# Hybrid encoder step on 8 cores: block sums of x moved from GpSimd to VectorE, and two low halves of tokens 512 to 1023 in a place of their own

## The chip, the cores and the metric

One Trainium2 chip, all 8 cores, one launch. Each core runs the same program on its own inputs and no core waits for another. The time is that of the slowest core, in microseconds on the device. The profile is that of one execution, and its page shows the slowest core, core 2 of 0 to 7; cores 0 to 3 are one die, 4 to 7 the other.

## The reference, cut to what matters

```python
h = rmsnorm(x, norm_g)                                   # x: 2048 prompt tokens x 1024 channels, and samples
proj = einsum('btd,de->bte', h, w_in)
pu, pg, q, k, v, ag, fl, cb, cc, cx, cgate = split(proj)
k = rmsnorm(k.reshape(B, T, 8, 64), k_norm_g)            # keys of ALL tokens: 1024 channels in, 512 out
...                                                      # attention, pooling and short convolution branches
x_out = x + einsum('bte,ed->btd', mixed, w_out)
```

Every core needs the keys of all 2048 tokens. The first quarter of the program is that one product, keys = x times wk, a 2048 x 1024 by 1024 x 512 matrix product in single precision, and the change lies there.

## The kernel before, in words

**Three matmuls for one.** A single precision product is made of three matmuls (L1637 to L1639): each operand is cut into a rounded high half and a low half, the remainder, and high x high, high x low and low x high are summed in a PSUM bank. ScalarE makes the high halves (`part_high_made` L975, `t_high` L990), VectorE the low ones by a subtraction (`part_low_made` L1252, `t_low` L1272). The low half of a block normally overwrites the block itself, "in place", so whoever still reads the raw block must be done first.

**Seven products for eight.** The tokens go in four passes, h = 0 to 3, of 512 tokens. In a pass x is a 2 x 2 matrix of blocks x11, x12, x21, x22 (256 tokens by 512 channels; first index the token half, second the channel half) and wk a 2 x 2 matrix w11, w12, w21, w22 (512 channels by 256 outputs). Pass 0 (`DIRECT`) makes the eight block products as they stand. Passes 1 to 3 (`SEVEN`) make seven, with block sums:

```python
SEVEN = (("x11", "w11", 0), ("x12", "w21", 0), ("s2", "t2", 1), ("s1", "t1", 2), ("s3", "t3", 1), ("x22", "t4", 3),
         ("s4", "w22", 2))
```

s1 = x21 + x22, s2 = s1 - x11, s3 = x11 - x21, s4 = x12 - s2, and in the same manner t1 = w12 - w11, t2 = w22 - t1, t3 = w22 - w12, t4 = w21 - t2, made once. A product is two units (o = 0 and 1, 128 outputs each) of 12 matmuls. TensorE goes through them in the order of the tuple, pass after pass, `product` holding the waits.

**Who makes the sums.** GpSimd applies the norm gain to the raw weights (L834), makes t1 and t3 (L857, L859), then s3 of pass 1, then `s1_made` (L842) and `s3_made` (L849) for passes 2 and 3; after that it has nothing until the token scales of the value stage. VectorE makes t2 and t4 (`turned_sum` L1266), s1 of pass 1 (L1323), s2 and s4 of every pass (`s2_made` L1280, `s4_made` L1286), all low halves and the output sums (`u2_made` L1294, `u3_made` L1298, `c_out` L1305).

**Order.** Each engine's queue is written out by hand and runs in order. VectorE around the start of pass 1: t2, s1, t4, s2, s4, low x11, low x12, low t2, low s2, low t1, low s1, low t3, low s3. Low x11 waits there for s3 and s2 of its pass, low x12 for s4, because they read the raw blocks that the low halves overwrite. In pass h VectorE, after u3 and the first two `c_out`, makes s2 and s4 of pass h + 1 and low x11 of pass h + 1, then two more `c_out`, low x12, low s2. ScalarE around the start of pass 1: high s1, high t1, two outputs of pass 0 (L1000), high t2, high s2, two outputs of pass 0, high t3, and then `p1_out` (L1006), which copies the bank of x11 times w11 out. `product` lets TensorE begin x12 times w21 of a pass, which adds onto the same bank, only when that copy is done:

```python
if i == 1:
    pe.wait_ge(by_act, act_before(h) + 1 + o)
```

**Loads.** SyncE issues every load, in order. For pass h of 2 and 3: it waits for s1 and s3 of pass h - 1 and loads x21, waits for the product with x22 of pass h - 2 and loads x22, waits for x11 and x12 times w of pass h - 1 and loads x11 and x12, then two rows for the token norms.

Of the kernel before, what the change touches and what calls it, by code (L numbers as in the profile page):

```python
# [239 lines left out]
def encoder_layer(nc, xg0, xg, xe, xr, xt, st, et, wk, wv, ws, wo, gain, gq, gk, bf, order, mask, smask, inv_cnt, inv_w,  # L240
                  pool_w, scale_p, conv_w, ck, cv, clf, past_u, past_z,
                  y_out, k_out, v_out, vs_out, lf_out, lfs_out, u_out, us_out, z_out, zs_out):
    with ExitStack() as ctx:
# [98 lines left out]
        for i, n in enumerate(W_TURNED):  # L342
            if n[0] == "t":
                w_raw[n] = at(w_at[i], f"{n}_raw", [P, 2, KH, P])
        w_lo["w12"] = at(WVH + SLOT, "w12_lo", [P, 2, KH, P], F32R)
# [172 lines left out]
        def part_low(n, h):  # L518
            if h == 0 and n in first_lo:
                return first_lo[n]  # L520
            return part_lo[n, h % 2 if len(x_at[n]) > 1 else 0]
# [107 lines left out]
        def _(sp):  # L629
# [69 lines left out]
            for h in range(2, ND):  # L699
# [5 lines left out]
                sp.wait_ge(k_mm, unit(h - 1, "x11"))  # L705
                load_part("x11", h)
                sp.wait_ge(k_mm, unit(h - 1, "x12"))
                load_part("x12", h)
# [95 lines left out]
        def _(pool):  # L804
# [33 lines left out]
            def s1_made(h):  # L838
                part_loaded(pool, "x21", h)
                part_loaded(pool, "x22", h)  # L840
                pool.wait_ge(k_mm, unit(h - 1, "s1"))
                pool.tensor_tensor(part_src("s1", h)[:, :, :], part_src("x21", h)[:, :, :], part_src("x22", h)[:, :, :],  # L842
                                   ALU.add).then_inc(s_made["s1"], 1)

            def s3_made(h):
                part_loaded(pool, "x11", h)
                if h > 1:
                    pool.wait_ge(k_mm, unit(h - 1, "s3"))
                pool.tensor_tensor(part_src("s3", h)[:, :, :], part_src("x11", h)[:, :, :], part_src("x21", h)[:, :, :],  # L849
                                   ALU.subtract).then_inc(s_made["s3"], 1)  # L850

# [9 lines left out]
            s3_made(1)  # L861
            for h in range(2, ND):
                s1_made(h)
                s3_made(h)
# [341 lines left out]
        def _(dve):  # L1206
# [34 lines left out]
            def part_low_made(n, h, cs=(0, 1)):  # L1241

                for c, ks in enumerate(cuts(n, h)):
                    if c in cs:
                        dve.wait_ge(part_h[n], part_count(n, h, 2 * c + 1))
                        if n == "x11" and h:
                            dve.wait_ge(s_made["s3"], h)
                        if h and n in ("x11", "s1"):
                            dve.wait_ge(s_made["s2"], h)
                        if h and n in ("x12", "s2"):  # L1250
# [18 lines left out]
            def t_low(n):  # L1269
# [3 lines left out]
                                  ALU.subtract).then_inc(t_l, 1)  # L1273

# [25 lines left out]
            def c_out(h, o, i, j, group, u, name, made):  # L1300
# [23 lines left out]
                              ALU.add).then_inc(s_made["s1"], 1)  # L1324
            dve.wait_ge(t24_made, 1)
            turned_sum("t4", "w21", "t2")
            s2_made(1)
            s4_made(1)
# [738 lines left out]
```

## Time and profile before

| what | us |
|---|---|
| median of 3 runs | 425.36 |
| lowest and highest of the 3 | 408.64, 451.95 |
| the profiled execution, its own time | 414.57 |
| its span on the slowest core (core 2) | 413.1 |
| its span on the fastest core (core 7) | 402.9 |

The span is from the first to the last instruction of a core; 1.5 us of the execution lie outside it. Times inside a trace are counted from the start of the span.

### The profile page before, as it was taken

What the parts mean: (1) busy time and instruction counts of PE and PEld (TensorE: products, weight loads), DVE (VectorE), ACT (ScalarE), POOL (GpSimd) and SP (SyncE); (2) the same over time, 40 slices, a digit from 0 to 9 for tenths busy, and PEclk for the clock granted to TensorE, in tenths of its full rate; (3) what the DMA queues carried; (4) which work ended last, traced back from release to release, by engine and by line L of the source; (5) the groups of instructions that cost most, each with busy time, mean ns of one, the idle gap of its engine ahead of it and who ended that gap; (6) DMA issues with size and microseconds to landing.
All of it is one profiled execution on the core that took longest, in us unless ns stands there. A gap on an engine that the chain in (4) does not pass through costs nothing.

```text
span 413.1 us, 9324 instructions; the slowest of 8 cores (402.9 to 413.1 us)
## 1 busy us (share of the span) xinstructions
PE 389.2 (94%) x3233; PEld 354.7 (86%) x3233; DVE 246.1 (60%) x479; ACT 221.3 (54%) x441; POOL 96.7 (23%) x100
## 2 busy tenths in 40 slices
PE   0798899999999999999999999989899999999997
PEld 0798899999998999999999996768688888988875
DVE  1669978497723033434524436762797998976833
ACT  3635745476355667764833313365895895660400
POOL 1485040400112213521233440885000000000000
PEclk9988988888889999899999989986999999999999
DMA  6887725414497467541401464640642161208003
GB/s 127 250 232 223 235 69 127 136 54 157 157 314 249 116 210 241 160 144 52 158 0 47 138 221 110 199 159 6 205 122 91 46 208 50 103 21 196 1 2 108
DMA packets 22941, 56.22 MB, mean 136 GB/s; under 512 B 5048, under 2 KB 11864, under 8 KB 21616
## 3 DMA queue, kind: packets, MB, share of 16 engines
q1 hardware_dynamic: 22896, 55.63, 44.4%
q8 instruction: 27, 0.44, 0.4%
q14 instruction: 18, 0.15, 0.2%
HBM read 53.34 MB, written 2.27 MB: 135 GB/s over the span
## 4 chain that ended last, share of the span: by engine, by line
PE 86%; DMA 4%; issue 4%; ACT 2%; DVE 2%; POOL 2%; SPq 0%; DVEq 0%; ACTq 0%; POOLq 0%
PE banks L1637 20%; PE banks L1639 19%; PE banks L1638 19%; PE banks L1942 7%; PE banks L1879 6%; PE banks L1931 4%; DMA w_raw<-wk 4%; PE banks L1667 1%; PE banks L1674 1%; ACT t L1199 1%; PE banks L1818 1%; POOL w_raw L834 1%; PE banks L1907 1%; PE banks L1740 1%; PE banks L1684 1%
## 5 line engine op out<-in xcount | busy, mean ns | idle before, releaser
L1637 PE MATMUL banks<-wv_hi,x_hi 128*128 128x260 f32 (+1 forms) x272 | 79.8, 293 | 0.0
L1639 PE MATMUL banks<-wv_hi,x_lo 128*128 128x260 f32 (+1 forms) x272 | 78.5, 288 | 0.0
L1638 PE MATMUL banks<-wv_lo,x_hi 128*128 128x260 f32 (+1 forms) x272 | 78.4, 288 | 0.0
L1199 ACT ACTIVATE t<-banks,neg_f,rk 128x256 f32<-128x256 f32 (+7 forms) x128 | 49.3, 479 | 24.2 <-PE banks L1881 20.9
L1637 PEld LDWEIGHTS banks<-wv_hi,x_hi 128*128 128x128 f32 (+1 forms) x272 | 51.9, 191 | 3.7 <-issue 3.3
L1639 PEld LDWEIGHTS banks<-wv_hi,x_lo 128*128 128x128 f32 (+1 forms) x272 | 51.8, 191 | 0.4
L1638 PEld LDWEIGHTS banks<-wv_lo,x_hi 128*128 128x128 f32 (+1 forms) x272 | 51.8, 191 | 0.4
L1637 PE MATMUL banks<-e_hi,slab_hi 128*128 128x272 f32 (+2 forms) x160 | 51.0, 319 | 0.0
L1639 PE MATMUL banks<-e_hi,slab_lo 128*128 128x272 f32 (+2 forms) x160 | 49.1, 307 | 0.0
L1638 PE MATMUL banks<-e_lo,slab_hi 128*128 128x272 f32 (+2 forms) x160 | 48.9, 306 | 0.0
L818 POOL TENSOR_TENSOR rk<-rk,neg_half 128x16 f32<-128x16 f32 x8 | 23.2, 2902 | 50.9 <-DVE rk L1233 50.9
L1031 ACT ACTIVATE v_raw<-banks,r_x 128x260 f32<-128x260 f32 x32 | 15.1, 472 | 36.7 <-PE banks L1639 36.7
L1637 PEld LDWEIGHTS banks<-e_hi,slab_hi 128*128 128x128 f32 x160 | 31.9, 199 | 3.2 <-issue 2.6
L1213 DVE SCALAR_TENSOR_TENSOR x_lo<-x_raw,g_in,x_hi 128x256 fp32r<-128x256 f32 (+1 forms) x64 | 26.3, 483 | 13.4 <-ACT x_hi L950 13.4
L1879 PE MATMUL banks<-q_n,k_raw 64*128 64x256 f32 (+7 forms) x256 | 30.1, 350 | 2.8 <-ACT t L1199 2.8
L1638 PEld LDWEIGHTS banks<-e_lo,slab_hi 128*128 128x128 f32 x160 | 32.0, 200 | 0.0
L1639 PEld LDWEIGHTS banks<-e_hi,slab_lo 128*128 128x128 f32 x160 | 31.7, 198 | 0.0
L1942 PE MATMUL banks<-mix_raw,slab_raw 128*128 128x272 f32 x128 | 31.1, 403 | 0.0
L1371 DVE TENSOR_TENSOR slab_lo<-slab_raw,slab_hi 128x1024 fp32r<-128x1024 f32 x20 | 24.8, 1249 | 9.9 <-ACT slab_hi L1037 9.6
L1233 DVE TENSOR_SCALAR rk<-banks,ez_x 128x8 f32<-128x8 f32 x16 | 2.9, 222 | 44.3 <-PE banks L1684 44.1
L1942 PEld LDWEIGHTS banks<-mix_raw,slab_raw 128*128 128x128 f32 x128 | 24.6, 194 | 5.4 <-issue 0.3
L1879 PEld LDWEIGHTS banks<-q_n,k_raw 64*128 64x128 f32 x256 | 20.0, 193 | 9.3 <-issue 6.8
(248 smaller groups left out, 946.4 us busy)
## 6 DMA issues: line engine op xcount, KB each, us to landing
slab_raw<-ws SPq DMA_DIRECT2D x20, 512.0 KB, 4.4
x_row<-xt SPq DMA_DIRECT2D x16, 512.0 KB, 4.8
x_raw<-xg SPq DMA_DIRECT2D x7, 1024.0 KB, 5.6
x_raw<-xg SPq DMA_DIRECT2D x13, 512.0 KB, 5.7
slab_raw<-wo SPq DMA_DIRECT2D x8, 512.0 KB, 6.0
w_raw<-wk SPq DMA_DIRECT2D x8, 256.0 KB, 6.4
cached<-ck SPq DMA_DIRECT2D x2, 1024.0 KB, 6.4
cached<-cv SPq DMA_DIRECT2D x2, 1024.0 KB, 6.8
```

The source lines that it names most:

```text
L818: return pool.tensor_tensor(dst, src, neg_half[0:src.shape[0], 0:src.shape[1]], ALU.pow)
L834: pool.tensor_tensor(w_raw[n][:, o, :, :], w_raw[n][:, o, :, :], g_in[:, KH * i:KH * i + KH].rearrange("p (k n) -> p k n", n=1).to_broadca ...
L1031: act.activation(dst, banks[0:rows, v_bank(v_before(g) + n), 0:VH], ACT.Copy, scale=r_x[0:rows, i:i + 1]).then_inc(v_taken, 1)
L1199: done = score_out(p, f, a, lambda out, src, h, j: act.activation(out, src, ACT.Identity, bias=neg_f[:, h // 4, j, h % 4:h % 4 + 1], scale ...
L1213: dve.scalar_tensor_tensor(low_x(g, k)[:, 0:W], x_raw[b][:, k, 0:W], g_in[:, k:k + 1], x_hi[b][:, k, 0:W].bitcast(F32), ALU.mult, ALU.subt ...
L1371: dve.tensor_tensor(slab_lo[b][:, :], slab_raw[b][:, :], slab_hi[b][:, :].bitcast(F32), ALU.subtract).then_inc(slab_l, 1)
L1637: pe.matmul(out, hi, rhi, start=first, stop=False, skip_group_check=onto)
L1638: pe.matmul(out, hi, rlo, start=False, stop=False, skip_group_check=onto)
L1639: return pe.matmul(out, lo, rhi, start=False, stop=last, skip_group_check=onto)
L1879: pe.matmul(out, k_raw[rows, p, P * j:P * j + P], q_n[rows, p, OWN * f:NOWN], start=True, stop=False)
L1931: mm = pe.matmul(banks[HD * a:HD * a + HD, 4, OWN * f:NOWN], v_raw[:, h // 4, j, vcols], cut(t[p % 2], a, f)[:, j % FT, :], start=(j == 0) ...
L1942: mm = pe.matmul(banks[:, slab_bank(n), 0:OS], slab_raw[buf(n)][:, P * e:P * e + P], mix_raw[:, e, :], start=(i == 0), stop=(i == KT - 1))
```

## The change

For tokens 512 to 1023 (pass 1) the low halves of x11 and x12 get places of their own, where the raw w11 and w12 lay, so low x11 no longer waits for s3 and s2, nor low x12 for s4; it waits for t1 (low x11) and t1 and t3 (low x12), which are the last readers of w11 and w12. VectorE's order at pass 1 becomes t2, s1, low x11, s2, low x12, s4, t4, low t2 and on as before. For passes 2 and 3 (tokens from 1024 on) VectorE makes s1 and s3 as well, with s1, s2, s3, s4 in this order ahead of low x11; GpSimd keeps s3 of pass 1 alone. SyncE waits in addition for s2 of the pass before ahead of x11, and for s4 ahead of x12.

```diff
+        second_lo = {"x11": at(KRAW + 4096, "x11_lo_second", [P, KH, GROUP], F32R),
+                     "x12": at(KRAW + 12288, "x12_lo_second", [P, KH, GROUP], F32R)}
...
         def part_low(n, h):
             if h == 0 and n in first_lo:
                 return first_lo[n]
+            if h == 1 and n in second_lo:
+                return second_lo[n]
...
                 sp.wait_ge(k_mm, unit(h - 1, "x11"))
+                sp.wait_ge(s_made["s2"], h - 1)
                 load_part("x11", h)
                 sp.wait_ge(k_mm, unit(h - 1, "x12"))
+                sp.wait_ge(s_made["s4"], h - 1)
                 load_part("x12", h)
...
-            s3_made(1)
-            for h in range(2, ND):
-                s1_made(h)
-                s3_made(h)
+            part_loaded(pool, "x11", 1)
+            pool.tensor_tensor(part_src("s3", 1)[:, :, :], part_src("x11", 1)[:, :, :], part_src("x21", 1)[:, :, :],
+                               ALU.subtract).then_inc(s_made["s3"], 1)
...
-                        if n == "x11" and h:
+                        if h == 1 and n in second_lo:
+                            dve.wait_ge(t13_made, 1 if n == "x11" else 2)
+                        if n == "x11" and h > 1:
                             dve.wait_ge(s_made["s3"], h)
-                        if h and n in ("x11", "s1"):
+                        if h > 1 and n == "x11" or h and n == "s1":
                             dve.wait_ge(s_made["s2"], h)
-                        if h and n in ("x12", "s2"):
+                        if h > 1 and n == "x12" or h and n == "s2":
                             dve.wait_ge(s_made["s4"], h)
...
+            def s1_made(h):
+                part_loaded(dve, "x21", h)
+                part_loaded(dve, "x22", h)
+                dve.wait_ge(k_mm, unit(h - 1, "s1"))
+                dve.tensor_tensor(part_src("s1", h)[:, :, :], part_src("x21", h)[:, :, :], part_src("x22", h)[:, :, :],
+                                   ALU.add).then_inc(s_made["s1"], 1)
+
+            def s3_made(h):
+                part_loaded(dve, "x11", h)
+                if h > 1:
+                    dve.wait_ge(k_mm, unit(h - 1, "s3"))
+                dve.tensor_tensor(part_src("s3", h)[:, :, :], part_src("x11", h)[:, :, :], part_src("x21", h)[:, :, :],
+                                   ALU.subtract).then_inc(s_made["s3"], 1)
...
+            part_low_made("x11", 1)
+            s2_made(1)
+            part_low_made("x12", 1)
+            s4_made(1)
             dve.wait_ge(t24_made, 1)
             turned_sum("t4", "w21", "t2")
-            s2_made(1)
-            s4_made(1)
-            part_low_made("x11", 1)
-            part_low_made("x12", 1)
             t_low("t2")
...
                 if h + 1 < ND:
+                    s1_made(h + 1)
                     s2_made(h + 1)
+                    s3_made(h + 1)
                     s4_made(h + 1)
                     part_low_made("x11", h + 1)
```

## Rows read from the trace of the kernel before

**Rows 1.** The page: span, TensorE's busy share, shares of the chain by engine.
```profile
span 413.1 us, 9324 instructions; the slowest of 8 cores (402.9 to 413.1 us)
...
PE 389.2 (94%) x3233; PEld 354.7 (86%) x3233; DVE 246.1 (60%) x479; ACT 221.3 (54%) x441; POOL 96.7 (23%) x100
...
PE 86%; DMA 4%; issue 4%; ACT 2%; DVE 2%; POOL 2%; SPq 0%; DVEq 0%; ACTq 0%; POOLq 0%
```

**Rows 2.** Spans and mean granted clock of the slowest and fastest core.
```profile
core 2: 413.1 us, clock 0.928
...
core 7: 402.9 us, clock 0.971
```

**Rows 3.** Timeline of TensorE, core 2: start, us, instruction, idle before and releaser.
```profile
39.54 0.30 PE L1639 MATMUL banks<-x_hi,w_lo 128*128 128x256 f32 x1
42.82 0.36 PE L1637 MATMUL banks<-x_hi,w_hi 128*128 128x256 f32 x1 [2.98 <-DVE x_lo L1252]
...
48.57 0.28 PE L1637 MATMUL banks<-s_hi,t_hi 128*128 128x256 f32 x1
...
57.71 0.30 PE L1637 MATMUL banks<-x_hi,t_hi 128*128 128x256 f32 x1
...
60.91 0.30 PE L1637 MATMUL banks<-s_hi,w_hi 128*128 128x256 f32 x1
...
64.17 0.39 PE L1637 MATMUL banks<-x_hi,w_hi 128*128 128x256 f32 x1
```

**Rows 4.** Timeline of VectorE, core 2, ahead of pass 1.
```profile
34.47 3.40 DVE L1323 TENSOR_TENSOR s_raw<-x_raw,x_raw 128x1024 f32<-128x1024 f32 x1
37.79 1.21 DVE L1266 TENSOR_TENSOR t_raw<-w_raw,t_raw 128x1024 f32<-128x1024 f32 x1
38.93 1.21 DVE L1280 TENSOR_TENSOR s_raw<-s_raw,x_raw 128x1024 f32<-128x1024 f32 x1
...
41.46 2.35 DVE L1252 TENSOR_TENSOR x_lo<-x_raw,x_hi 128x1024 fp32r<-128x1024 f32 x2
...
44.87 1.22 DVE L1252 TENSOR_TENSOR s_lo<-s_raw,s_hi 128x1024 fp32r<-128x1024 f32 x1
```

**Rows 5.** Timeline of ScalarE, core 2: high t3 and the first copy L1006.
```profile
42.83 1.08 ACT L990 ACTIVATE t_hi<-t_raw 128x1024 fp32r<-128x1024 f32 x1
44.57 0.39 ACT L1006 ACTIVATE p<-banks 128x256 f32<-128x256 f32 x1 [0.66 <-PE banks L1639]
```

**Rows 6.** Timeline of GpSimd, core 2: s3 of passes 1 and 2.
```profile
33.42 3.37 POOL L849 TENSOR_TENSOR s_raw<-x_raw,x_raw 128x1024 f32<-128x1024 f32 x1
...
58.02 2.38 POOL L849 TENSOR_TENSOR s_raw<-x_raw,x_raw 128x1024 f32<-128x1024 f32 x1 [0.81 <-PE banks L1639]
```

**Rows 7.** Timeline of VectorE, core 2, within pass 1, making ready pass 2.
```profile
58.33 0.75 DVE L1305 TENSOR_TENSOR k_raw<-banks,u 128x256 f32<-128x256 f32 x2
58.99 2.50 DVE L1280 TENSOR_TENSOR s_raw<-s_raw,x_raw 128x1024 f32<-128x1024 f32 x1
61.66 1.23 DVE L1286 TENSOR_TENSOR s_raw<-x_raw,s_raw 128x1024 f32<-128x1024 f32 x1 [0.17 <-DVE s_raw L1280]
62.80 1.22 DVE L1252 TENSOR_TENSOR x_lo<-x_raw,x_hi 128x1024 fp32r<-128x1024 f32 x1
```

**Rows 8.** Timeline of TensorE, core 7: starts of pass 1 and pass 3.
```profile
42.62 0.53 PE L1637 MATMUL banks<-x_hi,w_hi 128*128 128x256 f32 x1 [3.24 <-DVE x_lo L1252]
...
49.90 0.28 PE L1637 MATMUL banks<-s_hi,t_hi 128*128 128x256 f32 x1
...
86.57 0.35 PE L1637 MATMUL banks<-x_hi,w_hi 128*128 128x256 f32 x1 [0.67 <-DVE x_lo L1252]
```

**Rows 9.** Busy time by stretch of core 2, then core 7; the third number from the end is the granted clock.
```profile
44.00:48.00 4.00, 4.00 (x37) 4.00 (x36) 4.00 (x4) 2.40 (x4) 0.00 (x0) 1.00 0.89 269
...
56.00:60.00 4.00, 4.00 (x33) 4.00 (x32) 2.44 (x5) 1.06 (x1) 3.19 (x2) 0.81 0.47 131
...
44.00:48.00 4.00, 4.00 (x28) 4.00 (x27) 4.00 (x4) 1.05 (x3) 0.00 (x0) 0.74 0.82 247
```

More of the change, by code:

```diff
@@ L836, in gain @@
                                        ALU.mult).then_inc(w_gained, 1)
[L838 to L850, printed above, removed]
             gain("w11")
```

## The prediction, made before the changed kernel was run

> **What bounds the kernel now.** The page comes first: TensorE is busy 94% of the span and carries 86% of the chain that ended last, so the end moves only when TensorE's idle time or its clock moves [rows 1]. Then the cores: core 2 is the slowest, at a mean granted clock of 0.928, and core 7 ends 10.2 us sooner at 0.971 with the same program [rows 2]. The difference between them is clock, so "the time" here is core 2's, and the terms have to be worked out there. The change touches the key stage alone, up to some 110 us; the waits of TensorE there are few, and after the first loads one stands out. In TensorE's timeline pass 0 issues its last matmul at 39.54, and the first matmul of pass 1 (x11 times w11) starts at 42.82 after 2.98 us of idle time that low x11 on VectorE ended [rows 3]. VectorE's timeline shows why it is late: s1 ends at 37.87, and t4, s2 and s4 stand ahead of the two low halves that start at 41.46 [rows 4]. That idle time is what the first half of the change is about. The second view to read is the start of pass 2, since the second half of the change adds work ahead of it: there x22 times t4 begins at 57.71 and s4 times w22 at 60.91, so a product takes 3.20 us, s4 times w22 would end at 64.11, and pass 2 starts at 64.17 [rows 3]. Low x11 of pass 2 ends on VectorE at 64.02 [rows 7], and from its end to the matmul it takes 0.15 us (low x11 of pass 1, the first of two in 41.46 to 43.81, ends at some 42.67, the matmul starts at 42.82). So pass 2 starts just as its low x11 is there: it has no slack at all. On core 7, with the full clock there, pass 3 already waits 0.67 us for it [rows 8].
>
> **Part 1: low halves in their own place, pass 1.** Removed are the waits of low x11 for s2 and s3 and of low x12 for s4; no instruction is added, five change places on VectorE's queue. s1 still ends at 37.87, since it is drawn out to 3.40 us by s3 of pass 1 on GpSimd (33.42 to 36.79), which stays there [rows 4, 6]. Low x11 takes the place of t4: 37.79 to 39.00, and with the 0.15 us it allows a matmul at 39.15. Pass 0's last matmul is issued at 39.54 and the pitch is 3.20/24 = 0.133, so TensorE goes on at 39.67 without a pause. The new wait for t1 and t3 costs nothing: GpSimd had both done before it started s3 at 33.42. Low x12 ends around 41.3, s4 and t4 follow, and the five together end when they ended before (43.8), so low t2 and low s2 stay where they are; low s2 ends at 46.09 [rows 4].
>
> So 3.15 us (42.82 less 39.67) are free at first, but what is late next? x12 times w21 may begin only when ScalarE has copied x11 times w11 out (L1006). ScalarE's queue has high t3 ahead of that copy, at 42.83, and none of its work up to there waited for TensorE in pass 1, so that instruction doesn't get earlier. Its successor can start some 0.95 us later (an estimate: 1.08 less the overlap of some 0.1 by which neighbours on an engine overlap in the VectorE rows), takes 0.39 and ends at 44.2 [rows 5]; with 0.15 us x12 times w21 starts at 44.3. x11 times w11 is done at 39.67 + 3.20 = 42.87. So a new pause of 1.45 us stands one product further on. From 44.3 four products at 3.20 us bring x22 times t4 to 57.1, where it was 57.71: a gain of 0.6 us, not 3.
>
> Here the clock matters. After the long pause core 2 ran at a granted 1.00 between 44 and 48, at 0.81 again between 56 and 60 [rows 9]. The five products from 42.82 to 57.71 took 14.89 us where five times 3.20 are 16.0: the pause gave 1.1 us back. Whether a pause of 1.45 us brings that back too, the trace of core 2 doesn't show. If it does, x22 times t4 starts at 56.0 and the gain is 1.7; if not, 0.6.
>
> The rule that speaks against filling the pause stands in the Trainium skill, TensorE: Matmul & The Clock Gate, section Seeing it yourself: a current limiter lowers the clock of a whole die while its cores run dense matmuls, and holds it while that load lasts. By that rule TensorE stays at the low granted clock where the pause goes, and the sum below would be 415.9 by it and 414.8 without it; the level of 0.81 in core 2's rows agrees with the 13/16 that the page gives.
>
> **Part 2: s1 and s3 of passes 2 and 3 on VectorE.** GpSimd loses four instructions of 2.4 us that nothing queued behind needed. VectorE gets, in each of two passes, two of 128x1024 between `c_out` and low x11. Such an instruction takes 1.21 us alone and 3.40 behind a running one of GpSimd [rows 4]; GpSimd is then idle, so I take 1.21, or 1.14 from start to start (37.79 to 38.93). What is given back: s2 of pass 2 takes 2.50 instead of 1.21, since it waits for s3 on GpSimd, 58.02 to 60.40 [rows 6, 7]; that is 1.29 less. The 0.17 us of a wait for the instruction just before stands between s1 and s2 instead of between s2 and s4. Sum: 1.14 + 1.14 - 1.29 = 0.99 us by which low x11 is later against the products. Bounds: below, -0.1 (if the moved s1 fell into idle time; but `c_out` ends at 59.08 and s2 starts at 58.99, the queue is full); above, 2.3 (nothing given back).
>
> Low x11 had no slack, so the whole 0.99 us falls on TensorE, at the start of pass 2 and again of pass 3: 2.0 us. Behind it nothing is late: low x12 follows within 2 us and is needed 3.2 us after, low s2 another product later. High s1 and high s3 on ScalarE come later by 3 and 0.3 us, within time in which ScalarE idled before s2; the square of a row and SyncE's next loads behind it come as much later, and what they load is first read by s1 of pass 3, most of a pass after. SyncE's new waits, for s2 and s4 of the pass before, stand behind its waits for the products with x11 and x12 of that pass, which start after both are made, so they hold nothing up; the sums of pass 2 that it waits for ahead of x21 of pass 3 come 2.3 us later (s3 at 62.7 for 60.4), with the same spare time.
>
> **Sum.** Core 2: 2.0 lost, 0.6 to 1.7 gained, so 0.3 to 1.4 longer; I take the middle, 0.8 (a pause half as long may give half of it back). 414.57 + 0.8 = 415.4 us for an execution like the profiled one. After the key stage TensorE carries the chain and the shift passes through. The median of the runs shown, 425.36, lies 10.8 above this execution and the lowest 408.64 some 6 below; the runs of one kernel thus differ by more than every term here, as core 2 and core 7 do by clock. A difference of under 2% (8.3 us) is about what a measurement of this kernel cannot tell from no change.
>
> **The rivals.**
> - *The pauses of passes 2 and 3 don't appear* (faster a little): if TensorE reaches pass 2 later than I say, or s1 and s3 find a hole in VectorE's queue, only the gain of part 1 is left, 0.6 to 1.7: 413.4. For it: VectorE is busy 60% of the span. Against it: low x11 ends 0.15 us before the matmul [rows 3, 7]. A core like 7 could gain more: after its 3.24 us pause the granted clock was 0.74 between 44 and 48, that is, it had fallen towards 1.2 GHz, and x11 and x12 took 7.28 us (42.62 to 49.90) where core 2 took 5.75 [rows 3, 8, 9]; a shorter pause may spare these 1.5 us. But core 7 is not the one that ends last.
> - *The clock falls in the new pauses* (slower): the same fall, now behind the pauses at the start of passes 2 and 3 and on the slowest core. Price 1.5 us each, so 415.4 + 3.0 = 418.4. It decides from the point where the clock falls in these pauses too, as it did on core 7 in the long one. Against it: core 2 ran at 1.00 after 2.98 us, and core 7's 0.67 us before pass 3 is followed by a matmul of 0.35 us where the one after the long pause took 0.53 [rows 8].
> - *The change doesn't do what it says at pass 1:* the copy on ScalarE holds x12 up by the whole 3 us, because high t3 or high s2 comes later. Then nothing is gained and 2.0 lost: 416.6. Against it: s2 keeps its place in time.
>
> **How the numbers follow.** 0.55 for the forecast (414.9 to 416.0), 0.2 for the first rival, 0.12 for the fall of the clock, 0.08 for no gain, 0.05 for something else. All of these lie within 2% of the time before; only an unlike clock of whole executions carries it beyond, for which I leave 0.06 on each side. For the range of the time itself that clock is the larger unknown: from the lowest run with the best sum (408.64 - 3.6, part 1's 3.15 whole and more) to the median run with the clock falling (425.36 + 3.8), 405 to 429.
>
> **What would show it.** Right: TensorE runs on at the end of pass 0 with no wait for low x11; a wait of 1 to 1.7 us for ScalarE's L1006 ahead of x12 times w21; waits of about 1 us for low x11 at the start of passes 2 and 3 (1.6 where the clock is full); s2 of passes 2 and 3 at 1.21 us; no GpSimd work between 37 us and the token scales. Wrong: no pause ahead of x12 (then 1.5 us more are gained), no pauses at passes 2 and 3, or cores whose clock falls there.

## The result, and the profile after

The changed kernel took 427.69 us in the median of 4 runs (426.4 to 433.19), the kernel before 418.83 beside it (4 runs, 408.64 to 451.95): a ratio of 1.042, with a 95% interval of 1.0218 to 1.0621. It is slower, where no change that can be measured was forecast. Medians here are over all executions and ratios over the fast ones (no die over 1% longer than the other at a lower clock, no execution over 1.5% above the fastest), and even those are not free of a lowered clock: each execution of the changed kernel has at least one pair of cores (0 and 1, 2 and 3, 4 and 5, 6 and 7) at a mean granted clock under 0.93, and that is what had to be explained.

The page of the profiled execution: span, TensorE's share, the granted clock in 40 slices, the chain by engine.

```profile
span 426.4 us, 9327 instructions; the slowest of 8 cores (406.0 to 426.4 us)
...
PE 395.4 (93%) x3233; PEld 360.0 (84%) x3233; DVE 249.2 (58%) x483; ACT 221.3 (52%) x441; POOL 86.7 (20%) x96
...
PEclk9999999888888888888889969889999999999899
...
PE 77%; DMA 9%; issue 6%; DVE 6%; ACT 1%; SPq 0%; DVEq 0%; ACTq 0%
```

Instructions went as the diff says: four left GpSimd (96 for 100) and came to VectorE (483 for 479) [rows 1]. TensorE's busy time grew by 6.2 us with the same 3233 matmuls, so they ran at a lower clock, and the line of the clock shows where: 8 in one block from the 8th slice to the 21st. The cores, with span and mean granted clock:

```profile
core 0: 411.2 us, clock 0.971
core 1: 406.0 us, clock 0.975
core 2: 426.4 us, clock 0.910
core 3: 419.2 us, clock 0.917
core 4: 415.9 us, clock 0.953
core 5: 424.9 us, clock 0.941
core 6: 415.6 us, clock 0.924
core 7: 418.9 us, clock 0.920
```

Cores 2 and 3, and 6 and 7, agree with each other within 0.01 and not with the rest of their die. The waits, which the prediction was about, come next. TensorE's timeline, core 2, the starts in the key stage that answer to [rows 3]:

```profile
40.73 0.35 PE L1646 MATMUL banks<-x_hi,w_hi 128*128 128x256 f32 x1 [0.99 <-DVE x_lo_second L1245]
...
46.01 0.36 PE L1646 MATMUL banks<-x_hi,w_hi 128*128 128x256 f32 x1 [2.20 <-ACT p L997]
...
65.53 0.35 PE L1646 MATMUL banks<-x_hi,w_hi 128*128 128x256 f32 x1 [1.64 <-DVE x_lo L1245]
...
88.87 0.39 PE L1646 MATMUL banks<-x_hi,w_hi 128*128 128x256 f32 x1 [1.31 <-DVE x_lo L1245]
```

VectorE's timeline on the same core, low x11 of pass 1 and the queue ahead of pass 2, which answer to [rows 4, 7]:

```profile
36.03 3.42 DVE L1330 TENSOR_TENSOR s_raw<-x_raw,x_raw 128x1024 f32<-128x1024 f32 x1
39.38 1.21 DVE L1245 TENSOR_TENSOR x_lo_second<-x_raw,x_hi 128x1024 fp32r<-128x1024 f32 x1
...
58.64 0.74 DVE L1312 TENSOR_TENSOR k_raw<-banks,u 128x256 f32<-128x256 f32 x2
59.30 1.21 DVE L1272 TENSOR_TENSOR s_raw<-x_raw,x_raw 128x1024 f32<-128x1024 f32 x1
60.76 1.23 DVE L1287 TENSOR_TENSOR s_raw<-s_raw,x_raw 128x1024 f32<-128x1024 f32 x1 [0.24 <-DVE s_raw L1272]
61.90 1.22 DVE L1279 TENSOR_TENSOR s_raw<-x_raw,x_raw 128x1024 f32<-128x1024 f32 x1
63.03 1.22 DVE L1293 TENSOR_TENSOR s_raw<-x_raw,s_raw 128x1024 f32<-128x1024 f32 x1
64.17 1.22 DVE L1245 TENSOR_TENSOR x_lo<-x_raw,x_hi 128x1024 fp32r<-128x1024 f32 x1
```

ScalarE's timeline, high t3 and the copies of x11 times w11, which answer to [rows 5]:

```profile
44.41 1.07 ACT L981 ACTIVATE t_hi<-t_raw 128x1024 fp32r<-128x1024 f32 x1
45.36 0.67 ACT L997 ACTIVATE p<-banks 128x256 f32<-128x256 f32 x2
```

In this execution s1 of pass 1 begins 1.56 us later than in the one of before (36.03 for 34.47), and everything of pass 1 with it; times are compared with that taken off. The waits are the ones forecast. Now the clock. Busy time by stretch on core 6, then on core 3; the third number from the end of a row is the granted clock:

```profile
core 6 of [0, 1, 2, 3, 4, 5, 6, 7], span 415.6 us
...
44.00:47.00 3.00, 2.20 (x18) 2.23 (x19) 2.98 (x3) 3.00 (x6) 0.00 (x0) 1.00 1.01 347
...
49.00:55.00 6.00, 6.00 (x47) 6.00 (x46) 5.99 (x7) 2.96 (x4) 0.00 (x0) 0.81 0.37 101
...
200.00:207.00 7.00, 7.00 (x54) 7.00 (x54) 0.36 (x2) 4.57 (x9) 2.13 (x1) 0.81 0.50 115
208.00:215.00 7.00, 7.00 (x60) 6.82 (x57) 5.30 (x11) 6.19 (x15) 0.00 (x0) 0.98 0.54 163
...
core 3 of [0, 1, 2, 3, 4, 5, 6, 7], span 419.2 us
...
45.00:48.00 3.00, 2.90 (x14) 2.93 (x15) 3.00 (x4) 3.00 (x5) 0.00 (x0) 0.52 0.94 232
49.00:55.00 6.00, 6.00 (x53) 6.00 (x53) 6.00 (x7) 1.88 (x4) 0.00 (x0) 1.00 0.62 190
...
72.00:80.00 8.00, 8.00 (x62) 8.00 (x61) 2.79 (x5) 3.16 (x4) 0.00 (x0) 0.81 0.38 105
...
230.00:240.00 10.00, 10.00 (x84) 9.96 (x83) 2.73 (x8) 3.22 (x6) 4.18 (x7) 1.00 0.32 92
```

Both waited 2.2 us for the copy. Core 6 goes on at 1.00, and from 49 us it is granted 0.81 until some 209, 160 us on end. Core 3 falls to 0.52 (1.2 GHz) right behind the same wait, is back at 1.00 from 49, and gets its 0.81 only behind the next wait, from 71 to 229. In between the clock is flat at 0.81 whatever stage runs. So most of the time went into two stretches of some 160 us, on cores 2 and 3 and on 6 and 7, not into the waits themselves. The second slowest core, 5 with 424.9 us, has no such stretch: it and core 4 are at 0.81 from 372 us to the end, but for falls to 1.2 GHz in between, and it waits 6.6 us for the last weights. A lowering as late as that stands in most profiles below, the kernel before's too; no wait of TensorE of 0.5 us or more stands in the 9 us ahead of it on cores 4 and 5 here.

### The profile page after: what moved, and what is told of

Same layout as the page of the kernel before. It is cut to its first block, busy times and chain, and to the rows that moved or that the text cites. A ratio compares the mean times of both kernels' runs of the same rounds, so it can differ in the third digit from the quotient of the medians.

```text
span 426.4 us, 9327 instructions; the slowest of 8 cores (406.0 to 426.4 us)
## 1 busy us (share of the span) xinstructions
PE 395.4 (93%) x3233; PEld 360.0 (84%) x3233; DVE 249.2 (58%) x483; ACT 221.3 (52%) x441; POOL 86.7 (20%) x96
## 4 chain that ended last, share of the span: by engine, by line
PE 77%; DMA 9%; issue 6%; DVE 6%; ACT 1%; SPq 0%; DVEq 0%; ACTq 0%
PE banks L1646 19%; PE banks L1647 17%; PE banks L1648 17%; PE banks L1888 6%; PE banks L1951 5%; PE banks L1940 4%; DMA slab_raw<-wo 3%; DMA x_first<-xg 2%; DMA x_raw<-xg 2%; DMA w_raw<-wk 2%; PE banks L1683 1%; PE banks L1676 1%; ACT t L1190 1%; PE banks L1827 1%; DVE x_lo L1245 1%
## 5 line engine op out<-in xcount | busy, mean ns | idle before, releaser
L1646 PE MATMUL banks<-wv_hi,x_hi 128*128 128x260 f32 (+1 forms) x272 | 83.7, 308 | 0.0
L1647 PE MATMUL banks<-wv_lo,x_hi 128*128 128x260 f32 (+1 forms) x272 | 82.2, 302 | 0.0
L1648 PE MATMUL banks<-wv_hi,x_lo 128*128 128x260 f32 (+1 forms) x272 | 82.2, 302 | 0.0
L1646 PEld LDWEIGHTS banks<-wv_hi,x_hi 128*128 128x128 f32 (+1 forms) x272 | 57.0, 210 | 4.5 <-issue 4.0
L1647 PEld LDWEIGHTS banks<-wv_lo,x_hi 128*128 128x128 f32 (+1 forms) x272 | 57.1, 210 | 0.5
L1648 PEld LDWEIGHTS banks<-wv_hi,x_lo 128*128 128x128 f32 (+1 forms) x272 | 57.1, 210 | 0.5
L1951 PE MATMUL banks<-mix_raw,slab_raw 128*128 128x272 f32 x128 | 32.0, 411 | 2.4 <-DMA slab_raw<-wo 2.4
L1888 PE MATMUL banks<-q_n,k_raw 64*128 64x256 f32 (+7 forms) x256 | 28.9, 340 | 3.0 <-ACT t L1190 2.9
L941 ACT ACTIVATE x_hi<-x_raw,g_in 128x256 fp32r<-128x256 f32 (+1 forms) x64 | 26.5, 498 | 3.3 <-DMA x_raw<-xg 3.3
```

The lines of the kernel that those rows point to most:

```text
L941: act.activation(x_hi[b][:, k, 0:W], x_raw[b][:, k, 0:W], ACT.Copy, scale=g_in[:, k:k + 1]).then_inc(x_hi_done, 1)
L1646: pe.matmul(out, hi, rhi, start=first, stop=False, skip_group_check=onto)
L1647: pe.matmul(out, hi, rlo, start=False, stop=False, skip_group_check=onto)
L1648: return pe.matmul(out, lo, rhi, start=False, stop=last, skip_group_check=onto)
L1888: pe.matmul(out, k_raw[rows, p, P * j:P * j + P], q_n[rows, p, OWN * f:NOWN], start=True, stop=False)
L1951: mm = pe.matmul(banks[:, slab_bank(n), 0:OS], slab_raw[buf(n)][:, P * e:P * e + P], mix_raw[:, e, :], start=(i == 0), stop=(i == KT - 1))
```

## The experiments

The expectations name their theories by letters: A and B in the first four experiments, P and E from then on; their "158 us" is the length of a stretch to a few us. Below, "stretch" is one of these long ones at 0.81, and "low pairs" are pairs of which both cores had a mean clock under 0.93, counted over all executions of a kernel. In the runs of the kernel before that went beside the experiments there are 23 low pairs of 224; the changed kernel's first 4 runs have 6 of 16. The experiments were run in four sets, each on another chip and with the kernel before beside it (4 of 44, 4 of 44, 11 of 68 and 4 of 68 low pairs): first the four up to the sums alone; then the sums with short waits, the short and the long wait, and both fetched ahead; then the pause just under the short one, the copy made later, and the pauses taken out; then the last one. Counts compare best within a set.

**The kernel before against itself.**

```diff
(no line changed)
```

> The kernel before, once more against itself. Theory A (the clock that the chip grants to pairs of cores varies from execution to execution, whatever the kernel): the runs spread over more than 10 us again, those cores whose mean granted clock is 0.985 or more end at 402 to 404 us, those at 0.91 at 419 to 427, and the ratio to itself may miss 1 by 2 to 4%. Theory B (the changed kernel itself brings the low clock on): runs of 408 to 415 here, clear of those of the changed kernel, ratio within 1% of 1.

Measured: 426.93 us (8 runs, 414.8 to 436.21), where the kernel before beside it took 415.0 (11 runs, 409.32 to 426.33). Two copies of one program thus came out 2.9% apart, with low pairs in 9 of 32 and in 4 of 44. So low pairs belong to the kernel before too, their share wanders from one set of runs to another, and a single median is weak proof here. In its profile no core had a stretch (cores 0 and 1 were at 0.81 from 369 us on, to the end), and all of them fell to about half clock between 40 and 50 us, behind a wait for low x11. At full clock that wait is 4.66 to 4.68 us on six cores where core 2 of the first profile, at 0.81 in pass 0, had 2.98 [rows 3]:

```profile
43.68 0.55 PE L1637 MATMUL banks<-x_hi,w_hi 128*128 128x256 f32 x1 [4.67 <-DVE x_lo L1252]
```

**The changed kernel again.**

```diff
(no line of the changed kernel changed)
```

> The changed kernel once more. Theory A: its ratio comes nearer to 1 than the 1.042 first measured (0.98 to 1.03), and its cores at a full clock end within 1 or 2 us of those of the kernel before at a full clock (402 to 405 us). Theory B: again 1.03 to 1.05, cores 2, 3, 6, 7 or other pairs at 0.91 in most runs.

Measured: 428.34 us (6 runs, 426.07 to 431.04), ratio 1.0417 (1.0318 to 1.0516; on record as unclear, not as slower), 11 low pairs of 24, at least one in each run. This is the number of theory B and not that of A. What the change costs without a low clock can be read here too: the cores with a mean clock of 0.983 or more have a median span of 402.9 us (13 cores), against 401.4 for those of the kernel before in the same series (35 cores). That is 1.5 us.

**Pass 1 alone.**

```diff
@@ pass 1, VectorE's queue and the places of low x11, x12: as in the change
@@ passes 2 and 3: GpSimd makes s1 and s3, as before
```

> Only the first part of the change: low x11 and x12 of pass 1 in their own place, sums of passes 2 and 3 on GpSimd as before. Both theories: the wait for low x11 at the start of pass 1 goes from 3 us to under 1, a wait of about 2 us for ScalarE's copy of x11 times w11 stands ahead of x12 times w21, and passes 2 and 3 begin as before (0 to 0.7 us late). Theory A: cores at the same clock end 1 to 2 us sooner than those of the kernel before. Theory B, if this part is what brings the low clock on (it removes the pause that all cores have together): ratio 1.03 to 1.05 here as well.

Measured: 424.44 us (8 runs, 413.13 to 447.72), 8 low pairs of 32. The waits of pass 1 are the changed kernel's (1.0 for low x11, 2.19 for the copy), those of passes 2 and 3 are 0.60 to 0.76. In the profile cores 0 and 1 have a stretch from 49 to 208, the others none. The count shows nothing here, since the kernel before against itself had 9 of 32 in the same set; what speaks for this half is where the stretch begins, right behind its new wait. The cores at 0.983 or more have a median of 399.0: at like clock this half gains 2.4 us, so the order of pass 1 is worth something and its median of time hides it.

**The sums alone.**

```diff
-            for h in range(2, ND):
-                s1_made(h)
-                s3_made(h)
@@ VectorE
+                    s1_made(h + 1)
                     s2_made(h + 1)
+                    s3_made(h + 1)
                     s4_made(h + 1)
```

> Only the second part: s1 and s3 of passes 2 and 3 on VectorE, pass 1 as before with its wait of 3 us. Both theories: passes 2 and 3 begin with a wait for low x11 of 1.0 us at the low clock and 1.6 at the full one, 0.99 us more each than before. Theory A: cores at the same clock end 2 us later than those of the kernel before, ratio 0.99 to 1.02. Theory B, if this part brings the low clock on: ratio 1.03 to 1.05.

Measured: 429.09 us (6 runs, 428.18 to 431.17), 11 low pairs of 24. Pass 1 waits 4.66 us on core 2, as before at full clock; pass 2 waits 1.64 to 1.69 at full clock. Cores 2 and 3, 6 and 7 have a stretch from 71 or 72 to 230 or 231. Cores 4 and 5 have one as well, but from 26 to 185, so it began in pass 0, which the change leaves alone; there both had waited for the low half of a weight (1.15 and 1.17 us) until 21. Core 2's wait, and core 4's stretch:

```profile
67.60 0.36 PE L1638 MATMUL banks<-x_hi,w_hi 128*128 128x256 f32 x1 [1.69 <-DVE x_lo L1237]
```

```profile
27.00:43.00 16.00, 13.33 (x100) 13.11 (x99) 11.81 (x7) 7.28 (x13) 10.22 (x5) 0.81 0.87 227
47.00:185.00 138.00, 135.73 (x1024) 130.72 (x1023) 72.16 (x152) 77.62 (x143) 18.73 (x15) 0.81 0.50 156
```

At like clock this half costs 3.0 us (404.4). Each half by itself thus shows stretches behind its own new wait; by the count only the sums stand clear of the kernel before. That left two theories: P, the length of TensorE's pauses, or E, the sums on another engine.

**The same sums on VectorE, with short waits.** Low x11 goes ahead of s4, which it does not read.

```diff
                     s1_made(h + 1)
                     s2_made(h + 1)
                     s3_made(h + 1)
-                    s4_made(h + 1)
                     part_low_made("x11", h + 1)
+                    s4_made(h + 1)
```

> The sums of passes 2 and 3 on VectorE as in the changed kernel, but low x11 is made ahead of s4, so that it is ready as early as in the kernel before; pass 1 as before. Theory P: no pause at passes 2 and 3 beyond those of the kernel before (0 to 0.7 us), pairs under 0.93 as rare as for it, cores at the full clock within 1 us of it, median 410 to 425. Theory E: a pair at the low clock in nearly every run, median 427 to 431.

Measured: 416.99 us (6 runs, 406.36 to 427.08), 2 low pairs of 24. The waits are 0.76 to 0.82 at pass 2 and 1.14 to 1.19 at pass 3; on core 0:

```profile
66.14 0.35 PE L1638 MATMUL banks<-x_hi,w_hi 128*128 128x256 f32 x1 [0.76 <-DVE x_lo L1237]
...
87.76 0.36 PE L1638 MATMUL banks<-x_hi,w_hi 128*128 128x256 f32 x1 [1.14 <-DVE x_lo L1237]
```

With the same engine and the same sums, shorter waits bring the low pairs down from 11 to 2 of 24 (the kernel before beside it has 4 of 44): where the sums are made is not the cause.

**Longer waits, with the sums on GpSimd.** One idle sum of 128x1024, its result overwritten by s4, ahead of s4 in passes 2 and 3 of the kernel before; three of them (`range(3)`) for the long pause.

```diff
                     s2_made(h + 1)
+                    dve.wait_ge(s_made["s2"], h + 1)
+                    for _ in range(1):
+                        steps.link(dve.tensor_tensor(part_src("s4", h + 1)[:, :, :], part_src("s1", h + 1)[:, :, :],
+                                                     part_src("s2", h + 1)[:, :, :], ALU.add))
                     s4_made(h + 1)
```

> The kernel before, sums on GpSimd as they were, with one more VectorE sum of 128x1024 (into a buffer overwritten right after) ahead of low x11 of passes 2 and 3, so that TensorE waits there some 1.3 to 2 us at the full clock, as in the changed kernel. Theory P (a pause of 1 to 2 us after which both cores of a pair go on at the full clock sends the pair to 0.81 for some 158 us; who makes the sums doesn't matter): as with the sums on VectorE, nearly every run has a pair at a mean clock under 0.93, median 427 to 431 us, stretches of 0.81 that begin at some 70 to 75 us or 90 to 95. Theory E (the engine that makes the sums, VectorE or GpSimd, brings the low clock on): no more pairs than for the kernel before, median some 415 to 425, cores at the full clock 2 to 3 us later than those of the kernel before.

> The same with three such sums, so that the pause is some 4 to 4.5 us long at passes 2 and 3. Theory P: the clock of every core falls to 1.2 GHz after these pauses, as after the 3 us pause of pass 1, and rises again some 5 us later; no stretch of 158 us at 0.81 begins there, so the slowest core is earlier than with the short pause although it waits longer: cores without such a stretch some 10 to 14 us later than those of the kernel before (412 to 418), few pairs under 0.92, median 415 to 425. If the length of the pause doesn't matter (any pause sends pairs to 0.81): median over 435.

The short pause missed theory P's numbers: 418.14 us (6 runs, 415.46 to 455.6), 3 low pairs of 24. Its waits are 2.00 to 2.06 at pass 2, a little longer than meant, and in its profile 6 of 8 cores fall to 1.2 GHz behind the first of them. No stretch follows, not on cores 6 and 7 either, which waited 2.04 and 2.00 us at pass 3 without a fall. The long one: 428.93 us, ratio 1.0403 (1.0308 to 1.0498), above its forecast, and not one low pair in 24. TensorE's timeline and the stretches of its core 2:

```profile
70.30 0.55 PE L1641 MATMUL banks<-x_hi,w_hi 128*128 128x256 f32 x1 [4.66 <-DVE x_lo L1252]
```

```profile
70.00:74.00 4.00, 3.70 (x17) 3.73 (x18) 4.00 (x8) 0.60 (x2) 0.00 (x0) 0.50 0.50 189
76.00:90.00 14.00, 14.00 (x121) 14.00 (x120) 6.54 (x10) 5.14 (x8) 4.78 (x2) 1.00 0.37 114
...
110.00:200.00 90.00, 90.00 (x765) 85.44 (x764) 38.73 (x117) 55.48 (x122) 22.38 (x17) 1.00 0.62 189
```

The first matmul takes 0.55 us and the clock is at 0.50 until some 75; from 110 to 200 it is 1.00 throughout. All eight cores do this behind both waits. So what these rows show it to pay is its two waits of 4.7 us and the matmuls at 1.2 GHz behind them. A pause in which the clock falls is dear, but no stretch follows it here; theory P had to be narrowed to pauses in which the clock does not fall.

**A pause just under the short one**, the narrowed theory's own test: 3 of the 4 slices of one idle sum.

```diff
@@ as for the short one, with
+                    steps.link(dve.tensor_tensor(part_src("s4", h + 1)[:, 0:3, :], part_src("s1", h + 1)[:, 0:3, :],
+                                                 part_src("s2", h + 1)[:, 0:3, :], ALU.add))
```

> The kernel before, sums on GpSimd, with three quarters of the extra VectorE sum ahead of low x11 of passes 2 and 3 (128x768 into a buffer overwritten right after), so that TensorE waits some 1.6 to 1.75 us there, as it does at pass 2 with the sums on VectorE, and less than the 2.0 us after which most clocks fell to 1.2 GHz. Theory P (a pause after which the clock has not fallen leads to the 158 us at 0.81): a third to a half of the cores under 0.93, median 426 to 431, stretches that begin at 70 to 75 us or 93 to 98. If something about VectorE's sums is needed as well: a tenth of the cores under 0.93, median 413 to 420.

Measured: 442.61 us (6 runs, 427.8 to 456.83), above its forecast, and 16 low pairs of 24, where the kernel before in the same series has 11 of 68. TensorE's timeline and the stretches of core 4:

```profile
66.60 0.35 PE L1641 MATMUL banks<-x_hi,w_hi 128*128 128x256 f32 x1 [1.74 <-DVE x_lo L1252]
```

```profile
67.00:69.00 2.00, 2.00 (x19) 2.00 (x18) 2.00 (x3) 1.28 (x2) 0.00 (x0) 1.00 0.73 197
72.00:80.00 8.00, 8.00 (x62) 8.00 (x62) 3.44 (x5) 2.17 (x3) 0.83 (x1) 0.81 0.60 158
...
200.00:229.00 29.00, 29.00 (x223) 27.71 (x222) 9.18 (x25) 16.08 (x32) 6.50 (x3) 0.81 0.25 74
231.00:240.00 9.00, 9.00 (x76) 8.96 (x75) 2.16 (x5) 2.21 (x5) 4.00 (x6) 1.00 0.24 77
```

A wait of 1.74 us, 1.00 right behind it, 0.81 from 72 to 230: the changed kernel's stretch, made in the kernel before by 0.96 us of idle work, with the sums still on GpSimd. It is also worse than the pause of 4.7 us (442.61 beside a kernel before of 422.25, against 428.93 beside 416.48). Not every core obeys. In this profile, that of the fastest of the six executions, cores 0 and 1 waited the same 1.74 and kept 1.00; in the other two pairs one core fell at pass 2; and behind pass 3, where the six cores other than 4 and 5 waited 1.74 to 1.78 without a fall, no stretch began.

**Both fetched ahead.** The changed kernel with low x11 ahead of s4 and the copies ahead of high t3.

```diff
-            t_high("t3")
             for o in range(2):
                 p1_out(1, o)
+            t_high("t3")
@@ and low x11 ahead of s4, as above
```

> The changed kernel with two changes of order: low x11 of passes 2 and 3 ahead of s4, and ScalarE's copies of x11 times w11 of pass 1 ahead of high t3. Theory P: the waits of 2.2 us at x12 times w21 and of 1.6 to 2 us at passes 2 and 3 go, a wait of up to 1 us for low x11 of pass 1 stays; fewer pairs at the low clock than in the changed kernel, cores at the full clock 3 to 4 us earlier than in it (398 to 400), median 405 to 420. Theory E: a pair at the low clock in nearly every run, median 423 to 428.

Measured: 425.52 us (6 runs, 420.43 to 434.8), ratio 1.0339 (1.0259 to 1.0419), 14 low pairs of 24: more, where fewer were expected. The waits were cut, not removed: 1.0 for low x11 and 1.26 for the copy on core 2, 0.44 to 1.36 later. In its profile no core falls at 45 to 50, and cores 0 to 5 have a stretch from 48 or 49 to 209. It differs from the sums with short waits, 2 of 24 in the same set, only in what belongs to pass 1 and in SyncE's two added waits: so here it is the order of pass 1 that brings the low pairs.

**The copy made later**, so that its wait is as long as the old one at low x11: two idle copies of high t3 on ScalarE.

```diff
+            act.wait_ge(t13_made, 2)
+            for _ in range(2):
+                steps.link(act.activation(w_hi["t3"][:, :, :, :], w_raw["t3"][:, :, :, :], ACT.Copy))
             t_high("t3")
@@ and low x11 ahead of s4, as above
```

> The changed kernel with low x11 of passes 2 and 3 ahead of s4, and with two more ScalarE copies (high t3 made three times) ahead of the copies of x11 times w11 in pass 1, so that TensorE waits some 4.1 us there in place of 2.2. Theory P: the clock falls to 1.2 GHz in every core there, no stretch of 158 us at 0.81 begins at 49 us, pairs under 0.93 as rare as in the kernel before, median 408 to 420: faster than the changed kernel (428) and than the order without this wait (425), though TensorE waits 2 to 3 us longer. If a pause only costs its own length: cores at the full clock at 402 to 404 and pairs at 0.9 as in the changed kernel, median 425 to 430.

Measured: 422.49 us (6 runs, 413.53 to 432.88), ratio 1.0107 (0.9826 to 1.0388), 4 low pairs of 24. The wait is 4.54 us on core 2, all cores fall between 45 and 54, and none has a stretch from 49. Two pairs in the profile have one that begins later (185 and 240 us); what begins these is not shown. Three microseconds more of waiting for the copy than with both ahead thus cost nothing that these runs can tell, and low pairs are 4 of 24 for 14 (on another chip; the kernel before beside it has 11 of 68). The median lies 2 us above the forecast.

**The pauses taken out by order alone.** The changed kernel with these orders changed: s3 of pass 1 on VectorE too, low x11 ahead of s1 of pass 1, u2 ahead of low t4, high t2 ahead, the copies ahead of high t3, s1 ahead of u3, low x11 ahead of s4.

```diff
@@ VectorE, pass 1
+            part_low_made("x11", 1)
             part_loaded(dve, "x21", 1)
...
-            part_low_made("x11", 1)
             s2_made(1)
@@ VectorE, passes 2 and 3
+                if h + 1 < ND:
+                    s1_made(h + 1)
                 for o in range(2):
                     u3_made(h, o)
```

> All waits of TensorE from the end of pass 0 to pass 3 taken out by order alone: at pass 1 low x11 ahead of s1, s3 on VectorE behind low s2, u2 ahead of low t4, ScalarE's copies of x11 times w11 ahead of high t3; in passes 2 and 3 s1 ahead of u3, low x11 ahead of s4. Cores at the full clock end 4 to 5 us sooner than those of the kernel before, at 395 to 397. Theory P in its narrow form (a pause is needed): few stretches at 0.81, median 398 to 412, the fastest of all. In its wide form (what is needed is that the clock doesn't fall to 1.2 GHz between the first matmuls and the dense passes, with or without a pause): stretches of 158 us from 49 us on in about half of the cores, as in the order with both ahead, median 418 to 424.

Measured: 410.77 us (14 runs, 409.05 to 425.34), ratio 0.9974 (0.9936 to 1.0013), 2 low pairs of 56 where the kernel before beside it has 11 of 68. The waits on core 2 are 0.46, 0.23, 0.84 and 0.65. On other cores the last of these, at pass 2 for the copy of that pass, which stood behind the square of a row on ScalarE, was up to 3.35 us; cores 0 and 1 waited 1.30 and 2.77 there without a fall and without a stretch. At like clock the gain over the kernel before is 2.6 us (398.6 for 401.2), where 4 to 5 were forecast.

**The copies of passes 2 and 3 earlier as well.** They leave their old place at the head of the pass.

```diff
+                    for o in range(2):
+                        p1_out(h + 1, o)
                     row_squares(2 * h - 1)
```

> The order without pauses, and in addition ScalarE's copies of x11 times w11 of passes 2 and 3 ahead of a row's squares, high x22 and high s4, so that the wait of 0.6 to 3.3 us that some cores had there at pass 2 goes. If pauses without a fall of the clock are what leads to the stretches at 0.81: cores under 0.93 at most as rare as without it (4%), cores at the full clock within 1 us of 395, median 403 to 411, and faster than the kernel before in the same call by 1 to 4%. If the wait at pass 2 had kept the clock from dropping later, by letting it fall there in some cores: more pairs under 0.93 than in the run without pauses, median 412 to 424.

Measured: 411.47 us (13 runs, 408.35 to 414.98), ratio 0.995 (0.9907 to 0.9992) to a before of 413.94, no low pair in 52 where the kernel before has 4 of 68. The median is a little over its forecast of 403 to 411, and the gain of 0.5% is short of the 1 to 4% forecast. TensorE's timeline of core 2, what is left of the pauses up to pass 2 and one at pass 3, and the stretch of time behind that:

```profile
42.15 0.36 PE L1647 MATMUL banks<-x_hi,w_hi 128*128 128x256 f32 x1 [0.69 <-ACT p L994]
...
60.62 0.36 PE L1647 MATMUL banks<-x_hi,w_hi 128*128 128x256 f32 x1 [0.81 <-DVE x_lo L1241]
...
100.18 0.36 PE L1647 MATMUL banks<-s_hi,w_hi 128*128 128x256 f32 x1 [1.66 <-DVE k_raw L1308]
```

```profile
110.00:200.00 90.00, 90.00 (x764) 85.47 (x763) 32.62 (x103) 60.14 (x129) 24.38 (x17) 1.00 0.63 183
```

So not every pause is out. The wait at 100, ahead of s4 times w22 of pass 3 for an output sum on VectorE, is new in this order; it is 1.15 to 2.91 us on the eight cores, only core 0 falls behind it, and no core has a stretch after it.

This kernel keeps both parts of the change and is 4% shorter than the changed kernel's medians (411.47 for 427.69 and 428.34, of other series). Against the kernel before it gains 0.5% in the median; it is also the only kernel here all of whose runs stay under 415 us.

## Why the prediction was wrong

*The waits, which it had right.* TensorE had no wait of 0.3 us or more for low x11 of pass 1 on cores 1, 3 and 5, as forecast; on core 2 it had 0.99, since pass 0 ran at full clock there and was done sooner, and on the other four 0.99 or 1.00. The new wait for ScalarE's copy came on every core. The forecast had x12 times w21 start at 44.3, with the 1.56 us of this execution 45.9, and it started at 46.01; the wait is 2.20 instead of 1.45 since x11 times w11 was done earlier, at full clock (46.01 less 2.20 is 43.81, for 42.87 + 1.56 = 44.43). Low x11 of pass 2 was forecast 0.99 us later against the products. From the end of the `c_out` ahead to its own end VectorE took 4.94 us before (59.08 to 64.02) and 6.01 after (59.38 to 65.39), 1.07 more. The wait of 1.64 at the start of pass 2 is the 1.6 named for a full clock; at pass 3 it was longer than named, 1.31 on core 2 at 0.81 and 2.00 to 2.06 on the cores at full clock. s1 to s4 took 1.21 to 1.23 each. The first rival, no pauses at passes 2 and 3, falls with that; so does the third, the copy holding x12 up by the whole 3 us.

*The sum at like clock.* Forecast 0.8 us longer; the cores without a low clock show 1.5 (402.9 less 401.4), pass 1 alone a gain of 2.4 and the sums alone a loss of 3.0. The terms stood at 0.6 to 1.7 gained and 2.0 lost: both were larger than stated, and the difference is small, as said, in part because the two misses offset each other. The waits fit this (4.66 us at pass 1 in the kernel before at full clock for 2.98, and 2 us at pass 3).

*The step that failed* is the last of "How the numbers follow": "only an unlike clock of whole executions carries it beyond, for which I leave 0.06 on each side". It takes the clock for something that strikes the executions of both kernels alike, and prices the new waits at their own length. The granted clock answers to what the kernel does: behind waits of 1.0 to 2.2 us in which it does not fall, a pair of cores is often held at 0.81 for some 160 us. In the profile of the changed kernel's second set of runs core 7, with a stretch from 70 to 229, ends at 419.3, and cores 1 and 4, with as many falls to 1.2 GHz and no stretch, at 401.3 and 402.5: a price of 17 or 18 us, where the largest term of the sum is 2.0. (Cores 2 and 3, at 429.5 and 428.6, are at 0.81 a second time from 385 on.) The time of 427.69 lies within the range of 405 to 429 by luck, since that range was widened for a clock unlike from execution to execution; that the change would be clearly slower was given 0.06.

*The rival on the slower side had the sign of the clock's fall wrong.* It priced a fall to 1.2 GHz behind the new pauses at 1.5 us each. Such falls came, on cores 1, 3 and 5 behind the copy and on 0 and 4 at pass 3, and no stretch followed at once behind any of them. Three profiles have the waits of 1.0 and 2.2 us ahead of x11 and x12 of pass 1 (the changed kernel twice, pass 1 alone), 12 pairs of cores. In 9 pairs a core or both fell between 44 and 51 us, and none of these had a stretch from 49 or 50; in 3 pairs neither fell, and all 3 had one. With both fetched ahead neither core of any pair fell, and 3 of the 4 had one. The text also took the 1.00 that core 2 had after 2.98 us [rows 9] as a gain of the long pause; it did not ask what the absence of that pause, or a shorter one in its place, would do to the clock for the rest of the stage.

*What the Trainium skill's rule gave.* TensorE: Matmul & The Clock Gate, Seeing it yourself, has a current limiter take a whole die to 13/16 while its load lasts. The level agrees (0.81). So does the die in the profile of the kernel before that the prediction worked from: all four cores of die 0 were at 0.81 from 72 to 97 us, all four of die 1 at 1.00, and core 2's low clock of pass 0 ended with the pause ahead of pass 1. Core 0, then core 4:

```profile
72.00:97.00 25.00, 25.00 (x189) 24.91 (x188) 15.71 (x20) 15.06 (x21) 4.77 (x2) 0.81 0.31 97
72.00:97.00 25.00, 24.39 (x204) 24.07 (x204) 17.45 (x23) 15.38 (x20) 4.79 (x2) 1.00 0.36 121
```

In the later profiles the rows decide otherwise: it is pairs of cores, with the other pair of the same die at 1.00 under the same products, and the stretch ends after some 160 us in the middle of dense work (core 6 has TensorE busy for the whole of 200 to 207 and of 208 to 215, at 0.81 and then at 0.98). The sum of 415.9 by that rule missed the 427.69 as well.

*How far the cause is shown.* Shown: lengthened waits in the kernel before bring stretches without the change (16 of 24 low pairs, beside 11 of 68); the moved sums without the long waits don't (2 of 24), and with the new order of pass 1 as well they do (14 of 24 in the same set). The changed kernel with its waits at passes 1 and 2 cut to under 1 us has no low pair (0 of 52), but the kernel before has only 4 of 68 beside it. Not shown is what a wait needs beside its length, for the place matters too. Take the pairs in which both cores waited 0.99 us or more, at full clock, and neither fell: a stretch began some 5 us behind the copy of pass 1 in 6 of 7, behind low x11 of pass 2 (1.64 to 1.74 us) in 5 of 11, and at pass 3 (1.13 to 2.07 us) in none of 18, over the profiles of the changed kernel and of all experiments. That the fall of the clock protects rests on the long pause (0 of 24), on the copy made later (4 of 24 for 14) and on the 12 pairs; it was not tried by making it fall without changing a wait. Left open: why 160 us; why the pairs; why some pairs pass the same wait unharmed (cores 0 and 1, and 4 and 5, at pass 2 of the changed kernel, 1.64 and 1.69 us, no stretch); what begins the late lowerings from 360 us on; and what begins those that the kernel before has, 9 low pairs of 32 in one set of its runs and 4 of 68 in another (waits in pass 0 may be one such cause, as on cores 4 and 5 of the sums alone; that was not tried). Not tried were the waits for the last weights (2.4 us on core 2, 6.6 on core 5), which are part of the chain's 9% for DMA (4% before [rows 1]).

## What to carry to other kernels

A short pause of the busiest engine can cost far more than itself: here 1.74 us at pass 2 and again at pass 3 cost more than 4.7 at both, and more than none. So don't trade a long pause for two short ones without a look at each core's granted clock. In a profile read spans beside clocks core by core before any wait, and look for a flat stretch of clock that outlasts the stage it began in; then ask what TensorE did just before it. And where a kernel's own copies differ by 3%, compare how many cores were held low, and the spans of cores at like clock, beside the medians.

## What the runs showed of the hardware that was not expected

- The stretches last 159 to 161 us wherever they begin (26.2 to 185.2, 48.1 to 208.9, 70.4 to 229.0), on both cores of a pair at the same time, while the neighbouring pair may run at 1.00. Those that begin after 360 us run into the end of the program, and in the first profile of the kernel before they are shorter (core 2 at 0.81 from 52 to 111).
- Those of pass 1 and pass 2 begin 4 to 5 us after TensorE goes on from the wait (44.80 to 48.8 on core 6, 65.53 to 70.4 on core 2, 66.60 to 71.6 in the pause just under the short one).
- Whether the clock falls to 1.2 GHz behind a wait of about 2 us differs between cores with the same wait: 2.20 us ahead of x12, core 3 at 0.52 and core 2 at 1.00. Behind 4.54 us or more at full clock all did.
- ScalarE's queue decided the change's first half: a copy of 0.4 us behind a high half of 1.07 held TensorE for 2.2 us.
